# Cross-attention: projection and core in one stage, and probabilities times values from high and low parts

## What was changed

The stages `xproj` and `xattn` become one. The keys' last turn is mixed with the scores of heads 0 and 1. The unit of output weights is loaded and split within the same stage, for both slots, and the next two units are loaded there as well; the first 6 of 8 input tiles of the first slot's output products are made there, 4 ahead of head 3's value products and 2 behind them. The value products take high and low parts (`v_hi`, `v_lo`, `prob_t`, `prob_t_lo`) through `product3`, 12 matmuls a head where 4 float32 ones stood; VectorE makes the low parts. Their banks change from head to head. The scores stay float32.

```diff
+HEADS_AHEAD = 6
...
+    def load_more(self, sp, S):
+        for slot in range(2):
+            sp.wait_ge(S.sem("next_split"), slot + 1)
+            sp.dma_start(self.m.w_raw[:, slot, :], self.src[self.first + 2 + slot]).then_inc(self.more[slot], 16)
...
-    def out_products(self, pe, S, slot, j):
+    def out_products(self, pe, S, slot, j, tiles=range(KD // 2, KD), start=True):
         pe.wait_ge(S.sem("next_split"), slot + 1)
-        for k in range(KD // 2, KD):
+        for k in tiles:
             product3(nc, m.bank[OUT_BANK + 2 * slot + j][:, :], m.w_hi[:, slot, c], m.w_lo[:, slot, c],
-                     m.o_hi[:, k, :], m.o_lo[:, k, :], start=(k == KD // 2), stop=False)
+                     m.o_hi[:, k, :], m.o_lo[:, k, :], start=(start and k == tiles[0]), stop=False)
...
 # pair_pe, the output stage's products
-        end = KD // 2 if first == "out" else KD
+        begun = first == "out" or (first == "heads" and slot == 0)
+        left = range(KD // 2) if first == "out" else range(HEADS_AHEAD, KD) if begun else range(KD)
...
 # cross_attention
-        v_mem = sb("v_mem", [P, MT, D])
+        prob_t_lo = nc.alloc_sbuf_tensor_at(f"x{i}_prob_t_lo", [P, X_HEADS, MT, T], F32R, offset=q_at)
+        v_hi, v_lo = sb("v_hi", [P, MT, D], F32R), sb("v_lo", [P, MT, D], F32R)
...
                 ring.loads(sp, S, w, first + 2, 5, 1)
+                out_early.load(sp, S, 6)
+                out_early.load_more(sp, S)
...
+            def value_bank(h, c):
+                return m.bank[(0 if h == 2 else 4) + c]
...
+                def values(h):
+                    pe.wait_ge(S.sem("turned_lo"), 2 * h + 2)
+                    for c in range(2):
+                        if h == 1:
+                            pe.wait_ge(S.sem("o_lo"), c + 1)
+                        elif h == 2:
+                            pe.wait_ge(S.sem("exp_done"), TT * (h + 1))
+                        elif h == 3:
+                            pe.wait_ge(S.sem("o_lo"), 2 + c + 1)
+                        for st in range(MT):
+                            d = slice(h * X_DIM + c * P, h * X_DIM + (c + 1) * P)
+                            last = product3(nc, value_bank(h, c)[:, :], v_hi[:, st, d], v_lo[:, st, d],
+                                            prob_t[:, h % 2, st, :], prob_t_lo[:, h, st, :],
+                                            start=(st == 0), stop=(st == MT - 1))
+                        last.then_inc(S.sem("o_done"), 1)
+
+                pe.wait_ge(S.sem("v_lo"), MT)
+                keys(4, 0)
+                keys(4, 1)
+                pe.wait_ge(S.sem("v_lo"), 2 * MT)
+                scores(0)
+                keys(5, 0)
+                scores(1)
+                keys(5, 1)
+                turn_weights(0)
+                scores(2)
+                pe.wait_ge(S.sem("moved1"), 8)
+                values(0)
+                turn_weights(1)
+                scores(3)
+                turn_weights(2)
+                values(1)
+                values(2)
+                turn_weights(3)
+                for j in range(2):
+                    pe.wait_ge(S.sem("o_lo"), 4)
+                    out_early.out_products(pe, S, 0, j, range(KD // 2))
+                values(3)
+                for j in range(2):
+                    pe.wait_ge(S.sem("o_lo"), 6)
+                    out_early.out_products(pe, S, 0, j, range(KD // 2, HEADS_AHEAD), start=False)
...
 # VectorE
+                def turned_rests(h):
                     for st in range(MT):
+                        dve.wait_ge(S.sem("turned_out"), 2 * h + st + 1)
+                        nc.vector.tensor_tensor(prob_t_lo[:, h, st, :], turned_bank(st)[:, :],
+                                                prob_t[:, h % 2, st, :].bitcast(F32), ALU.subtract)\
+                            .then_inc(S.sem("turned_lo"), 1)
...
-        with Stage(nc, f"xattn{i}") as S:
-            @S.block.sync
-            def _(sp):
-                out_early.load(sp, S)
-                scores(0)
-                scores(1)
-                for h in range(X_HEADS):
-                    pe.wait_ge(S.sem("scaled"), h + 1)
-                    if h:
-                        pe.wait_ge(S.sem("turned_out"), 2 * h)
...
-                    if h + 2 < X_HEADS:
-                        scores(h + 2)
-                    pe.wait_ge(S.sem("turned_out"), 2 * h + 2)
-                    for c in range(2):
-                        if h:
-                            pe.wait_ge(S.sem("o_lo"), 2 * (h - 1) + c + 1)
-                        for st in range(MT):
-                            last = nc.tensor.matmul(m.bank[6 + c][:, :],
-                                                    v_mem[:, st, h * X_DIM + c * P:h * X_DIM + (c + 1) * P],
-                                                    prob_t[:, h % 2, st, :], start=(st == 0), stop=(st == MT - 1))
-                        last.then_inc(S.sem("o_done"), 1)
```

More of the change, by code:

```diff
@@ L165, in __init__ @@
         self.loaded = [ctx.enter_context(nc.semaphore(f"{name}_early{slot}")) for slot in range(2)]
+        self.more = [ctx.enter_context(nc.semaphore(f"{name}_more{slot}")) for slot in range(2)] \
+            if kind == "heads" else None
     def load(self, sp, S, turns=None):
@@ L244, in __init__ @@
             S.made[f"w_early{slot}"] = early.loaded[slot]
+            if early.more is not None:
+                S.made[f"w_loaded{slot}"] = early.more[slot]
     def loads(self, sp, S, src, first, turns, base, width=UNIT):
@@ L347, in pair_pe @@
         pe.wait_ge(S.sem(f"{free}{slot}"), i + base + 1)
-        end = KD // 2 if first == "out" else KD
+        begun = first == "out" or (first == "heads" and slot == 0)
+        left = range(KD // 2) if first == "out" else range(HEADS_AHEAD, KD) if begun else range(KD)
         for j, k in [(j, k) for k in range(ring.early.ahead, KD) for j in range(2)] if first == "pairs" and slot == 0 else \
-                [(j, k) for j in range(2) for k in range(end)]:
+                [(j, k) for j in range(2) for k in left]:
             w_hi, w_lo = ring.tile(slot, j * KD + k)
             last = product3(nc, m.bank[bank + 2 * slot + j][:, :], w_hi, w_lo, *x_tiles(k),
-                            start=(k == 0 and first != "out"), stop=(k == end - 1))
-            if k == end - 1:
+                            start=(k == 0 and not begun), stop=(k == left[-1]))
+            if k == left[-1]:
                 last.then_inc(S.sem(f"w_used{slot}" if j else f"tile_done{slot}"), 1)
@@ L373, in _ @@
         def _(sp):
-            ring.loads(sp, S, w, first + 2, turns - 1, 1)
+            if early.more is None:
+                ring.loads(sp, S, w, first + 2, turns - 1, 1)
             then.load(sp, S, turns)
@@ L1556, in cross_attention @@
         o_region(nc, ctx, m, f"x{i}")
+        q_at = (nc.sbuf_base + 31) // 32 * 32
         q_t = sb("q_t", [P, KD, T])
+        prob_t_lo = nc.alloc_sbuf_tensor_at(f"x{i}_prob_t_lo", [P, X_HEADS, MT, T], F32R, offset=q_at)
         k_t = sb("k_t", [P, KD, MEM])
-        v_mem = sb("v_mem", [P, MT, D])
+        v_hi, v_lo = sb("v_hi", [P, MT, D], F32R), sb("v_lo", [P, MT, D], F32R)
         with Stage(nc, f"xproj{i}") as S:
@@ L1573, in cross_attention @@
             w, first = io["w_xattn"], 12 * i
+            prob = S.sb("prob", [P, 2, TT, MEM])
+            prob_t = S.sb("prob_t", [P, 2, MT, T], F32R)
+            top = S.sb("top", [P, 2, TT])
+            ntop = S.sb("ntop", [P, 2, TT])
+            total = S.sb("total", [P, 2, TT])
+            part = S.sb("part", [P, 2, TT])
             @S.block.sync
@@ L1580, in _, with score_bank, turned_bank @@
                 ring.loads(sp, S, w, first + 2, 5, 1)
+                out_early.load(sp, S, 6)
+                out_early.load_more(sp, S)
             def tile_bank(turn, slot, j):
-                return m.bank[4 + j if turn == 4 and slot == 0 else 2 * slot + j]
+                return m.bank[{(4, 0): 4, (5, 0): 6, (5, 1): 4}.get((turn, slot), 2 * slot) + j]
+            def score_bank(h, half):
+                return m.bank[2 * (h % 2) + half]
+            def turned_bank(st):
+                return m.bank[6 + st]
+            def value_bank(h, c):
+                return m.bank[(0 if h == 2 else 4) + c]
             @S.block.tensor
@@ L1617, in _, with keys @@
                             mnorm.sem("h_ready") if c == 0 else None)
[L1618 to L1623, removed]
+                def keys(turn, slot):
+                    tiles(turn, slot, MEM, lambda k: (mem_hi[:, k, :], mem_lo[:, k, :]))
@@ new lines, in scores @@
+                def scores(h):
+                    pe.wait_ge(S.sem(f"moved{h % 2}"), 6 + 2 * (h // 2))
+                    for half in range(2):
+                        if h >= 2:
+                            pe.wait_ge(S.sem("exp_done"), TT * (h - 2) + 2 * half + 2)
+                        for t in (2 * half, 2 * half + 1):
+                            for c in range(2):
```

(136 more changed lines are left out.)

## The program it belongs to

```python
def memory_cross_attention(h, mem_n, w_q, w_kv, w_o):
    b, s, _ = h.shape                       # s = 512, D_MODEL = 1024
    m = mem_n.shape[1]                      # 256; X_HEADS = 4, X_HEAD_DIM = 256
    q = (h @ w_q).reshape(b, s, X_HEADS, X_HEAD_DIM) * (X_HEAD_DIM ** -0.5)
    kv = mem_n @ w_kv
    k = kv[..., :D_MODEL].reshape(b, m, X_HEADS, X_HEAD_DIM)
    v = kv[..., D_MODEL:].reshape(b, m, X_HEADS, X_HEAD_DIM)
    scores = jnp.einsum('bshd,bmhd->bhsm', q, k).astype(jnp.float32)
    p = jax.nn.softmax(scores, axis=-1).astype(v.dtype)
    o = jnp.einsum('bhsm,bmhd->bshd', p, v).reshape(b, s, D_MODEL)
    return o @ w_o

# each layer i of the second block
x = x + attention_or_pool(...)
x = x + memory_cross_attention(rmsnorm(x, xattn_norm[i]), rmsnorm(mem, mem_norm[i]), ...)
x = x + conv_gated_ffn(rmsnorm(x, ffn_norm[i]), ...)
```

## Baseline

| what | number |
|---|---|
| time, median of 3 runs | 3897.84 us |
| profiled execution: its own time / its span | 3895.61 us / 3893.3 us |
| PE (TensorE matmul) busy | 3783.0 us, 97% |
| DVE (VectorE) busy | 2485.7 us, 64% |
| ACT (ScalarE) busy | 1510.2 us, 39% |
| mean granted TensorE clock | 0.988 |
| DMA, mean | 81 GB/s |

### One profiled run, no edit

The page is one execution under the profiler, slowest core; times in us unless marked ns, Lnnn a source line. Parts: engine busy times, 40 slices in busy tenths (PEclk is TensorE's granted clock), DMA queues, the critical chain, the costliest instruction groups (busy, mean ns, idle before and its releaser), DMA issues. The chain is left out here.

```text
span 3893.3 us, 49836 instructions
## 1 busy us (share of the span) xinstructions
PE 3783.0 (97%) x19260; PEld 3099.3 (80%) x19260; DVE 2485.7 (64%) x3296; ACT 1510.2 (39%) x2113; POOL 337.0 (9%) x211
## 2 busy tenths in 40 slices
PE   9999999999999999999999999989999999999998
PEld 7988864988988898785597898865877888877886
DVE  7764766657664766576766776576647763547753
ACT  4342431444342433342244334356334532334531
POOL 2310000001420330000000241010000000000000
PEclk9999999999999999999999999989999999999999
DMA  3223220012222322221001222311312222322222
GB/s 134 97 92 108 80 85 1 1 39 101 99 95 88 108 99 91 100 96 55 1 1 66 97 97 95 107 39 46 130 65 95 96 89 99 108 76 87 97 92 81
DMA packets 52733, 314.80 MB, mean 81 GB/s; under 512 B 6638, under 2 KB 7472, under 8 KB 24436
## 3 DMA queue, kind: packets, MB, share of 16 engines
q1 hardware_dynamic: 52596, 312.94, 22.9%
HBM read 308.65 MB, written 2.10 MB: 80 GB/s over the span
## 5 line engine op out<-in xcount | busy, mean ns | idle before, releaser
L145 PE MATMUL bank<-hidden_hi,w_hi 128*128 128x512 f32 (+1 forms) x2400 | 909.1, 379 | 15.5 <-DVEq L363 6.2
L146 PE MATMUL bank<-hidden_lo,w_hi 128*128 128x512 f32 (+1 forms) x2400 | 905.1, 377 | 0.0
L147 PE MATMUL bank<-hidden_hi,w_lo 128*128 128x512 f32 (+1 forms) x2400 | 904.8, 377 | 0.0
L275 DVE TENSOR_TENSOR w_lo<-w_raw,w_hi 128x2048 fp32r<-128x2048 f32 (+1 forms) x240 | 485.6, 2023 | 367.5 <-ACT w_hi L270 362.4
L270 ACT ACTIVATE w_hi<-w_raw 128x2048 fp32r<-128x2048 f32 (+1 forms) x238 | 403.1, 1694 | 564.5 <-PE bank L147 527.8
L145 PEld LDWEIGHTS bank<-hidden_hi,w_hi 128*128 128x128 f32 x2400 | 452.6, 189 | 114.4 <-DVEq L262 15.8
L147 PEld LDWEIGHTS bank<-hidden_hi,w_lo 128*128 128x128 f32 x2400 | 452.2, 188 | 83.4
L146 PEld LDWEIGHTS bank<-hidden_lo,w_hi 128*128 128x128 f32 x2400 | 452.6, 189 | 82.3 <-issue 0.2
L145 PE MATMUL bank<-ffn_act_hi,w_hi 128*128 128x512 f32 x704 | 273.9, 389 | 0.0
L147 PE MATMUL bank<-ffn_act_hi,w_lo 128*128 128x512 f32 x704 | 273.9, 389 | 0.0
L146 PE MATMUL bank<-ffn_act_lo,w_hi 128*128 128x512 f32 x704 | 273.9, 389 | 0.0
(11 more groups left out here) (513 smaller groups left out, 7204.9 us busy)
## 6 DMA issues: line engine op xcount, KB each, us to landing
w_raw<-in_w_gu SPq DMA_DIRECT2D x131, 1024.0 KB, 4.7
w_raw<-in_w_down SPq DMA_DIRECT2D x96, 704.0 KB, 4.0
w_raw<-in_w_in SPq DMA_DIRECT2D x28, 1024.0 KB, 4.7
w_raw<-in_w_xattn SPq DMA_DIRECT2D x24, 1024.0 KB, 4.8
w_raw<-in_w_out SPq DMA_DIRECT2D x8, 1024.0 KB, 6.0
w_raw<-in_w_xattn_o SPq DMA_DIRECT2D x8, 1024.0 KB, 4.7
hyena_dft<-in_c_dft SPq DMA_DIRECT2D x6, 1024.0 KB, 7.5
w_raw<-in_w_qkv SPq DMA_DIRECT2D x6, 1024.0 KB, 4.7
```

What stands on the lines that cost most here:

```text
L145: nc.tensor.matmul(out, w_hi, x_hi, start=start, stop=False)
L146: nc.tensor.matmul(out, w_hi, x_lo, start=False, stop=False)
L147: return nc.tensor.matmul(out, w_lo, x_hi, start=False, stop=stop)
L275: nc.vector.tensor_tensor(self.lo[:, slot, 0:width], self.raw[:, slot, 0:width], self.hi[:, slot, 0:width].bitcast(F32), ALU.subtract)\
```

## Expected

TensorE, busy for 97% of the span, was taken to bound the kernel. Waits 6.7, products 3.5 and clock 3.3 us made 13.5 us a layer, 27 us for two, off 3897.84: 3870 us, range 3860 to 3881 us.

## On the chip

Change in run time: -0.69%.

The kernel takes 3870.85 us after the change (4 runs, 3869.38 to 3878.09), against 3899.09 us before (4 runs). The ratio is 0.9931 with a 95% interval of 0.9919 to 0.9944: 28 us less, with 22 to 32 us inside the interval.

The account below looks back on a forecast made before the run.

Parts of the forecast that it names:

- The waits: Cross-attention core: other work fills TensorE's idle time of 8.2 us a layer, of which 6.7 us was counted as removed.
- The value products: Each head's value products: twelve split matmuls, about 2.7 us, replace 3.60 us in float32, saving 3.5 us a layer.
- The clock: Head 2's value products, first output products, first layer's scores and transposes: TensorE without idling keeps its clock, 3.3 us a layer.
- The way to the other side: Heads wait some 4 us for low parts from ScalarE and VectorE, clock falls, giving 3902 us; chance of slower 0.01.

## Looking back

### Why the prediction was right, and where its sum was not

The main cause of the 28 us is that TensorE's waits in the core of the cross-attention were filled with work that has to be done anyway. With the new order alone and the value products left in float32 the kernel took 3873.2 us against 3898.6 us before, which is 25.4 us of the 28; with the products split alone, in the old stages, it took 3901.1 us and was no faster. By the traces I estimate that about 17 us of the 25 are the waits themselves and about 8 us a lowered clock behind them. The forecast was 3870 us in a range of 3860 to 3881 us, and 3870.85 us was measured. Its terms are compared below on a stretch of each layer, from the first product of the memory rows with the value weights to the last output product.

- The waits. The forecast counted 8.2 us of idle time a layer and took 6.7 us of it as removed. Measured: 0.5 us is left, so 7.7 us went. It was undersized because the stage boundary that remains costs 0.54 us where 1.5 us was set aside. Each filled wait is also worth more than its row: a row counts idle time from the modelled end of the matmul before (0.39 us, where the step to the next is 0.23 us), and the first matmul behind a wait steps on after 0.34 us. I estimate from these that the five waits before, less the one after, hold about 0.8 us a layer that no term held. That these waits count at least one for one was tested: without the output products done early, TensorE waited 3.1 us more in a layer, and the stretch grew by 3.3 to 3.4 us.
- The value products. The forecast was 0.9 us a head, 3.5 us a layer, from 3.60 us in float32 against twelve steps of 0.22 to 0.23 us. Measured: 0.7 us a head and 2.7 us a layer. This term was mis-sized, since 3.60 us is the time to the modelled end of the last matmul, which overlaps the next one; from start to start the group costs 3.43 us, against 2.71 us for the split one. The Trainium skill, "FP8 and Floating Point Precision", section "TensorE Precision Notes", says that true float32 takes four passes through the array; the trace agrees, with 3.43 / 4 = 0.86 us for a float32 matmul of 512 columns and 0.23 us for one of a split product, a ratio of 3.8; a split product needs three of these.
- The clock. The forecast was 3.3 us a layer. In the second layer the stretch before held two falls of the clock of 1.6 us each, at head 2's value products (5.20 us in place of 3.60) and at the first output products (windows of 4 us at 0.60); the first layer had a third, at the first transposes and second scores, of about 1.7 us. None is left in the stretch. That head 2's fall goes with the 2.55 us wait ahead of it is borne out: with the split of the output weights moved so that the wait was 0.79 us, head 2 took 3.70 us in both layers. What the forecast left out is the clock elsewhere. About 25 us behind the stretch, in the next stage, stands a wait of 2.0 us in every kernel; behind it the clock stayed at 1.00 before the change and dropped to 0.68 and 0.69 after it, which takes 1.6 us a layer back. Whether the change causes this is not shown: the same drop stood in three of four layers of two kernels with the old order, and in neither layer of the new order with float32 products.
- The sum for the second layer: 7.7 us of waits, 2.7 us of products, 3.2 us of clock and 0.8 us of restarts make 14.4 us, and the stretch shortened by 14.5 us (131.8 to 117.3 us); in these traces 1.6 us comes back behind it. The first layer shortened by 16.4 us (133.7 to 117.3 us), the 1.9 us more being for the most part its third fall of the clock. Together 30.9 us, or 27.7 us less the drops in the next stage. The mechanism of the forecast was right; that its 27 us came so near to 28 us was in part luck, as a waits term too small (6.7 us where 8.5 us went, with the restarts), a products term too large (3.5 us for 2.7 us) and falls of the clock that come and go between layers partly cancelled.
- The way to the other side, low parts that arrive too late for each head, did not happen in the changed kernel, but it is real. In the old stages with split products, the low parts of head 2's probabilities stood behind 2.3 us of weights, 1.3 us of output parts and the scaling of head 3 in VectorE's queue; TensorE waited 6.5 us there, all its waits grew by 4.8 us a layer, and the whole gain of the products, 2.7 us a layer, was gone.

That the clock depends on what TensorE did before is in line with the Trainium skill, "TensorE: Matmul & The Clock Gate", section "What's actually happening", which says that the throttled state is the default and activity releases it, and that the monitor's window runs freely, so that the point of the change of clock varies. The traces agree on the two levels, with steps of 0.43 us for 512 columns in a fall and 0.23 us outside it, and on the variation, in falls that come behind one and the same wait in one layer and not in the other.

What stays open: how much each single move in the new order (keys between the scores, banks by head, weights split early) is worth, and how often the clock falls behind the 2.0 us wait in each kernel. One execution of each was profiled.

### What to carry to other kernels

On a kernel whose bounding engine is nearly always busy, look for the stages in which it is not, and list its waits there: 8.2 us of waits a layer, in a program of 3.9 ms, were worth 12 to 14 us a layer, the lowered clock behind them included, once independent work (a unit of keys, output products of finished heads) was put between the producer and the consumer. Price a group of pipelined matmuls from start to next start, not by its printed duration. When a low part is added to an operand, place its subtraction in VectorE's queue by the time TensorE needs it, since behind other work it can cost more than the cheaper products save (4.8 us of waits against 2.7 us here).

### What the runs showed of the hardware that was not expected

A wait of the same length lowers the clock in one place and not in another. Counted over both layers of the six kernels profiled, one execution of each, the clock fell:

| wait of TensorE | falls behind it |
|---|---|
| 0.5 to 0.8 us, in the stretches | 0 of 16 |
| 1.7 us, ahead of head 3's value products | 0 of 4 |
| 1.9 us, ahead of the first output products | 4 of 8 |
| 2.0 us, in the next stage | 7 of 12 |
| 2.24 us, ahead of the first transposes | 3 of 6 |
| 2.55 and 6.5 us, ahead of head 2's value products | 4 of 4 |

This is the window behind the 2.0 us wait in the old stages with split products, second layer, where the kernel before had a clock of 1.00:

```profile
3543.60:3547.60 4.00, 4.00 (x15) 3.18 (x14) 3.23 (x5) 2.83 (x4) 0.00 (x0) 0.72 0.54 225
```

A fall costs 1.5 to 1.8 us where it was measured, and 2.1 us behind the 6.5 us wait, so two profiled executions can differ by that at a wait which the change between them does not touch. With only the split of the output weights moved, the stretch shortened by 5.2 us in one layer and by 1.6 us in the other, and nearly all of that difference is one such fall of 1.7 us, which stood in layer 1 before the edit and in layer 2 after it, and so counts twice.
